# Rotary embedding by shifted copies on ScalarE, key blocks projected feature-major alone, index scores one projection later

## What was changed

- `rotate` and its banks and matrices are gone. ScalarE copies the unrotated block partition group by partition group to its shifted place in a buffer (`TA` or the new `RVA`, which lies over the memory of `RV`, used later); the sign is in the constant `inv`, and so in the sine.
- `lin_mixed` is `lin_few`: both parts of a joined block come out feature-major in one bank, the key once. ScalarE copies the key twice, and the narrow part to `ACC`, from which `by_token` turns it with two small products on the identity.
- Index scores, and VectorE's and ScalarE's steps on them, come about one projection block later. Retention variance and mean of heads 2 and 3 come one gate block later. Some weight splits change places with ropes.

```diff
-            def lin_mixed(c, b, b2, w, xh, xl, ready=None):
+            def lin_few(c, b, n, xh, xl, ready=None):
                 for u in range(2):
                     h, l = weights(2 * where[c] + u, 4)
                     for k in range(4):
                         x = 4 * u + k
                         if ready:
                             pe.wait_ge(*nth(ready[0], ready[1][x]))
-                        mm3(b[:, 0:256], h[:, k, 0:128], l[:, k, 0:128], xh[:, x, :], xl[:, x, :], x == 0, x == 7)
-                    for a in range(2):
-                        xs = slice(a * 128, a * 128 + 128)
-                        for k in range(4):
-                            x = 4 * u + k
-                            t = mm3(b2[:, a * w:a * w + w], xh[:, x, xs], xl[:, x, xs], h[:, k, 128:128 + w], l[:, k, 128:128 + w],
-                                    x == 0 and a == 0, x == 7)
+                        t = mm3(b[0:n, 0:256], h[:, k, :], l[:, k, :], xh[:, x, :], xl[:, x, :], x == 0, x == 7)
                     t.then_inc(S("used"), 1)
+
+            def by_token(name, copied_from, w, sem):
+                b = take(pe, name)
+                evicted(pe, copied_from)
+                for a in range(2):
+                    t = mm(b[:, a * w:a * w + w], ACC[64:64 + w, a * 128:a * 128 + 128], ident[64:64 + w, 64:64 + w], a == 0, a == 1)
+                t.then_inc(S(sem), 1)
...
             lin_fm(("w2iq", 1), [take(pe, ("iq", 1))], H0, L0)
-            rotate(0, ("iq", 0), TR[0], 2, 0)
-            lin_mixed(("w2ik", 0), take(pe, "ik"), take(pe, "ikw"), 8, H1, L1, hn)
-            rotate(1, ("iq", 1), TR[1], 2, 0)
+            lin_few(("w2ik", 0), take(pe, "ik"), 72, H1, L1, hn)
             lin_fm(("w2rq", 0), [take(pe, ("rq", 0))], H1, L1)
-            rotate(2, "ik", TR[0], 1, 0)
+            lin_fm(("w2rq", 1), [take(pe, ("rq", 1))], H1, L1)
+            by_token("ikw", "ik", 8, "iw_t")
             logits_ix(0, 2)
-            lin_fm(("w2rq", 1), [take(pe, ("rq", 1))], H1, L1)
-            rotate(3, ("rq", 0), TR[1], 2, 1)
+            lin_fm(("w2rk", 0), [take(pe, ("rk", 0))], H1, L1)
             logits_ix(2, 6)
-            lin_fm(("w2rk", 0), [take(pe, ("rk", 0))], H1, L1)
-            rotate(4, ("rq", 1), TR[0], 2, 1)
+            lin_fm(("w2rk", 1), [take(pe, ("rk", 1))], H1, L1)
             logits_ix(6, 8)
-            lin_fm(("w2rk", 1), [take(pe, ("rk", 1))], H1, L1)
-            rotate(5, ("rk", 0), TR[1], 2, 1)
             lin_tm(("w2rv", 0), [take(pe, ("rv", 0))], 2, H1, L1)
-            rotate(6, ("rk", 1), TR[0], 2, 1)
...
-            lin_mixed(("w2kv", 0), take(pe, "ak"), take(pe, "av"), 64, H1, L1)
-            rotate(8, ("aq", 1), TR[0], 2, 0)
-            ret_var(2)
-            ret_mean(3)
-            rotate(9, "ak", TR[1], 1, 0)
+            lin_few(("w2kv", 0), take(pe, "ak"), 128, H1, L1)
             for h in range(4):
                 lin_fm(("w2rg", h), [take(pe, ("rg", h))], H1, L1)
                 if h == 0:
+                    ret_var(2)
+                    ret_mean(3)
+                    by_token("av", "ak", 64, "av_t")
+                elif h == 1:
                     ret_var(3)
...
+            def shifted(x, T, n, kind):
+                if x > 1:
+                    a.wait_ge(*nth("rope", x if x > 6 else x - 1))
+                A = RVA if x < 7 and x % 2 else TA
+                half = 64 if kind else 32
+                for p in range(0, 128, half):
+                    q = p + half if p // half % 2 == 0 else p - half
+                    t = a.activation(A[p:p + half, 0:n, :], T[q:q + half, 0:n, :], ACT.Copy)
+                t.then_inc(S("rot"), 1)
+
+            def rope_in_twice(x, name, c, T, w):
+                done(a, *c)
+                a.wait_ge(*nth("rope", x - 1))
+                b = bank(name)
+                a.activation(ACC[64:64 + w, :], b[64:64 + w, 0:256], ACT.Copy)
+                a.activation(T[64:128, 0, :], b[0:64, 0:256], ACT.Copy)
+                copy_out(name, T[0:64, 0, :], b[0:64, 0:256])
+                evicted(a, name)
+                shifted(x, T, 1, 0)
...
-            ahead("w2iq", 1)
-            ahead("w2ik", 0)
-            rope_in(2, "ik", ("w2ik", 0), TR[0], 1)
-            ahead("w2rq", 0)
+            through("w2rq", 0)
+            evicted(a, ("iq", 0))
+            shifted(0, TR[0], 2, 0)
+            through("w2rq", 1)
+            evicted(a, ("iq", 1))
+            shifted(1, TR[1], 2, 0)
+            rope_in_twice(2, "ik", ("w2ik", 0), TR[0], 8)
+            through("w2rk", 0)
             rope_in(3, ("rq", 0), ("w2rq", 0), TR[1], 2)
+            rope_in(4, ("rq", 1), ("w2rq", 1), TR[0], 2)
             relu_ix(0, 2)
-            ahead("w2rq", 1)
-            rope_in(4, ("rq", 1), ("w2rq", 1), TR[0], 2)
-            relu_ix(2, 6)
...
+                A = RVA if x < 7 and x % 2 else TA
+                step(v.tensor_tensor(T, A[:, 0:n, :], s, ALU.mult))
+                prev()
                 v.tensor_tensor(dst, dst, T, ALU.add).then_inc(S("rope"), 1)
...
+            norm(par("mixn"), None, H1, L1, "hn_t", "hn_h", "hn_l")
+            through("w2rq", 0)
             rope_scaled(0, ("iq", 0), ("w2iq", 0), TR[0])
-            norm(par("mixn"), None, H1, L1, "hn_t", "hn_h", "hn_l")
-            ahead("w2iq", 1)
+            rope_scaled(1, ("iq", 1), ("w2iq", 1), TR[1])
             rope_rest(0, ("iq", 0), TR[0], 2, 0, IQ[:, 0:2, :])
-            rope_scaled(1, ("iq", 1), ("w2iq", 1), TR[1])
-            lin("w2ik", 0)
+            through("w2rq", 1)
+            rope_rest(1, ("iq", 1), TR[1], 2, 0, IQ[:, 2:4, :])
+            rope_rest(2, "ik", TR[0], 1, 0, IK.unsqueeze(1))
+            through("w2rk", 0)
+            rope_rest(3, ("rq", 0), TR[1], 2, 1, RQ[:, 0:2, :])
+            rope_rest(4, ("rq", 1), TR[0], 2, 1, RQ[:, 2:4, :])
...
-            ret_var(2)
-            ret_mean(3)
             rope_rest(9, "ak", TR[1], 1, 0, AK.unsqueeze(1))
             v.wait_ge(*nth("ix_sel", 1))
             for h in range(4):
                 ahead("w2rg", h)
                 if h == 0:
+                    ret_var(2)
+                    ret_mean(3)
+                elif h == 1:
                     ret_var(3)
...
-        inv[:, c] = t[np.arange(128) % half]
+        inv[:, c] = t[np.arange(128) % half] * np.where(np.arange(128) // half % 2, f(1), f(-1))
```

More of the change, by code:

```diff
@@ L8 @@
 PARN = [8, 48, 4, 1, 4, 8, 8, 8, 8, 8, 8, 8, 8]
-CON = [("ident", 128), ("sel", 4), ("ones", 128), ("ra", 128), ("rr", 128), ("inv", 2), ("idxw", 8), ("scanm", 512),
+CON = [("ident", 128), ("sel", 4), ("ones", 128), ("inv", 2), ("idxw", 8), ("scanm", 512),
        ("glam", 256), ("pool", 2048), ("dec", 1536), ("tri", 128), ("iota", 128)]
@@ L32 @@
 at_mm at_m at_e at_d at_tr at_v at_yh
-sgy rg_l mg mg_h mg_l
+iw_t av_t sgy rg_l mg mg_h mg_l
 f2_s f2_t f2_yh f2_yl f2_yb ple_h ple_l
@@ L227, in program @@
         TR = [ar(0, 512, 2), ar(512, 512, 2)]
-        TA = ar(1024, 512, 2)
+        TA, RVA = ar(1024, 512, 2), ar(7424, 512, 2)
         IK = ar(1536, 256)
@@ L449, in program @@
         job("q_stat", 3)
-        put(("iq", 0), ("iq", 1), ("rot", 0), "ik", "ikw", ("rot", 1))
+        put(("iq", 0), ("iq", 1), "ik")
         ix_jobs = lambda *n: put(*[("ix", k) for k in n])
-        put(("rq", 0), ("rot", 2))
+        put(("rq", 0))
+        put(("rq", 1), "ikw")
         ix_jobs(0, 1)
-        put(("rq", 1), ("rot", 3))
+        put(("rk", 0))
         ix_jobs(2, 3, 4, 5)
-        put(("rk", 0), ("rot", 4))
+        put(("rk", 1))
         ix_jobs(6, 7)
-        put(("rk", 1), ("rot", 5))
-        put(("rv", 0), ("rot", 6))
+        put(("rv", 0))
         put(("rv", 1), ("rs", 0))
@@ L463, in program @@
         put(("aq", 0), ("rvar", 0), ("rm", 1), ("rw", 2), ("rs", 3))
-        put(("aq", 1), ("rot", 7), ("rvar", 1), ("rm", 2), ("rw", 3))
-        put("ak", "av", ("rot", 8), ("rvar", 2), ("rm", 3), ("rot", 9))
+        put(("aq", 1), ("rvar", 1), ("rm", 2), ("rw", 3))
+        put("ak")
         at_jobs = lambda n: put(*([("atv", (n - 3) // 2)] if n >= 3 and n % 2 else []),
@@ L470, in program @@
             if h == 0:
+                put(("rvar", 2), ("rm", 3), "av")
+            elif h == 1:
                 put(("rvar", 3))
@@ L1028, in tensor_program @@
             down_fm("f1", "f1d", 10, 11, ("f1_yl", "f1_yb"))
[L1030 to L1033, removed]
             def logits_ix(lo, hi):
@@ L1143, in tensor_program @@
             lin_fm(("w2aq", 1), [take(pe, ("aq", 1))], H1, L1)
-            rotate(7, ("aq", 0), TR[1], 2, 0)
             ret_var(1)
@@ L1576, in rope_in @@
                 copy_out(name, T[:, 0:n, :], two(bank(name))[:, 0:n, :])
+                evicted(a, name)
+                shifted(x, T, n, 3 <= x < 7)
+            def shifted(x, T, n, kind):
[14 more added lines that the diff above has]
+                copy_out(name, T[0:64, 0, :], b[0:64, 0:256])
+                evicted(a, name)
+                shifted(x, T, 1, 0)
```

(69 more changed lines are left out.)

## What the kernel has to compute

```python
def rope(t, pos):
    half = t.shape[-1] // 2
    ...
    return jnp.concatenate([t1 * cos - t2 * sin, t2 * cos + t1 * sin], axis=-1).astype(t.dtype)
...
        u = rms_norm(h, mix_norm[i])
        z = u @ w_in[i]
        (aq, ak, av, iq, ik, iw, rq, rk, rv, rg, ga, gb) = jnp.split(z, split_points, axis=-1)

        aq = rope(aq.reshape(b, s, A_HEADS, A_HEAD_DIM), positions)
        ak = rope(ak[:, :, None, :], positions)[:, :, 0, :]
        iq = rope(iq.reshape(b, s, IDX_HEADS, IDX_DIM), positions) * (IDX_DIM ** -0.5)
        ik = rope(ik[:, :, None, :], positions)[:, :, 0, :]
        iw = iw * (IDX_HEADS ** -0.5)
        y_a = dsa_attention(aq, ak, av, iq, ik, iw, n_sel)   # index scores, top 64 keys, softmax

        rq = rope(rq.reshape(b, s, R_HEADS, R_QK_DIM), positions).astype(jnp.float32)
        rk = rope(rk.reshape(b, s, R_HEADS, R_QK_DIM), positions).astype(jnp.float32)
        y_r = group_norm_heads(retention(rq, rk, rv), ret_gn[i]).astype(x.dtype) * jax.nn.silu(rg)
```

## Where the time went without the edit

| what | value |
|---|---|
| median of 3 runs | 1179.83 us (1179.48 to 1184.14) |
| profiled execution's own time | 1178.78 us |
| its span in the profile | 1176.9 us, mean granted clock 0.971 |
| PE busy | 1118.8 us (95%) |
| PEld busy | 953.7 us (81%) |
| DVE busy | 710.2 us (60%) |
| ACT busy | 499.2 us (42%) |
| chain that ended last | PE 73%, DVE 8%, ACT 2% |

### Profiler output for the unedited kernel

One profiled execution on the slowest core, in us unless ns is written; L12 is line 12 of the kernel. 1 busy time (PEld: TensorE's weight loads), 2 busy tenths in 40 slices (PEclk: granted clock), 3 DMA queues, 4 the chain that ended last, 5 costly groups with the idle time before them and its releaser, 6 DMA issues.

```text
span 1176.9 us, 19144 instructions
## 1 busy us (share of the span) xinstructions
PE 1118.8 (95%) x8016; PEld 953.7 (81%) x8016; DVE 710.2 (60%) x1125; ACT 499.2 (42%) x760; POOL 0.2 (0%) x4
## 2 busy tenths in 40 slices
PE   4899996899999999999999999999999999999997
PEld 3689886645555554999999888998889999999997
DVE  1879767423323334785865687877655776555667
ACT  3673233211111113654344543347864454444455
POOL 0000000000000000000000000000000000000000
PEclk9899988799999999999999999999999999999998
DMA  9945617899999947365544533333335545455320
GB/s 383 381 166 218 234 72 291 348 421 419 410 405 408 410 198 319 131 234 193 209 183 163 180 108 101 129 121 108 108 126 208 187 173 212 173 186 191 134 107 36
DMA packets 38154, 258.39 MB, mean 220 GB/s; under 512 B 4368, under 2 KB 5136, under 8 KB 7856
## 3 DMA queue, kind: packets, MB, share of 16 engines
q1 hardware_dynamic: 36720, 252.90, 55.8%
q10 hardware_dynamic: 1344, 4.21, 0.9%
HBM read 256.05 MB, written 1.05 MB: 218 GB/s over the span
## 4 chain that ended last, share of the span: by engine, by line
PE 73%; DVE 8%; ACT 2%; issue 2%; DVEq 0%; ACTq 0%
PE bank L525 72%; DVE wl L1782 2%; ACT wh L1242 1%; DVE xt L1832 1%; DVE hl L1849 1%; DVE acc L1844 1%; PE bank L900 0%; DVE rstd L1806 0%; PE bank L1088 0%; PE bank L858 0%; DVE arena L2000 0%; DVE acc L2039 0%; DVE raw L1821 0%; DVE early L1821 0%; DVE arena L2243 0%
## 5 line engine op out<-in xcount | busy, mean ns | idle before, releaser
L525 PE MATMUL bank<-hh,wh 128*128 128x256 f32 (+1 forms) x1256 | 366.2, 292 | 7.2 <-DVE hl L1802 3.8
L525 PE MATMUL bank<-hl,wh 128*128 128x256 f32 (+1 forms) x1256 | 361.0, 287 | 0.0
L525 PE MATMUL bank<-hh,wl 128*128 128x256 f32 (+1 forms) x1256 | 360.9, 287 | 0.2 <-issue 0.2
L1782 DVE TENSOR_TENSOR wl<-raw,wh 128x1024 fp32r<-128x1024 f32 (+4 forms) x238 | 268.7, 1168 | 82.5 <-ACT wh L1242 78.9
L1242 ACT ACTIVATE wh<-raw 128x1024 fp32r<-128x1024 f32 (+4 forms) x238 | 228.7, 1006 | 71.2 <-PE bank L525 71.2
L525 PEld LDWEIGHTS bank<-hh,wh 128*128 128x128 f32 x1256 | 243.5, 194 | 15.5 <-issue 11.9
L525 PEld LDWEIGHTS bank<-hl,wh 128*128 128x128 f32 x1256 | 243.6, 194 | 1.8 <-issue 0.5
L525 PEld LDWEIGHTS bank<-hh,wl 128*128 128x128 f32 x1256 | 243.6, 194 | 1.2
L525 PE MATMUL bank<-yh,wh 128*128 128x256 f32 x512 | 147.9, 289 | 5.2 <-DVE yl L1802 3.5
L525 PE MATMUL bank<-yh,wl 128*128 128x256 f32 x512 | 146.8, 287 | 0.0
L525 PE MATMUL bank<-yl,wh 128*128 128x256 f32 x512 | 146.8, 287 | 0.0
(11 more groups left out here) (270 smaller groups left out, 1355.4 us busy)
## 6 DMA issues: line engine op xcount, KB each, us to landing
raw<-in_gu SPq DMA_DIRECT2D x40, 1024.0 KB, 11.0
arena<-in_gu SPq DMA_DIRECT2D x24, 1024.0 KB, 9.9
raw<-in_gd SPq DMA_DIRECT2D x22, 1024.0 KB, 8.7
raw<-in_w_adt SPq DMA_DIRECT2D x14, 1024.0 KB, 6.2
raw<-in_f1g SPq DMA_DIRECT2D x11, 1024.0 KB, 4.9
raw<-in_f1d SPq DMA_DIRECT2D x11, 1024.0 KB, 4.9
raw<-in_f2g SPq DMA_DIRECT2D x11, 1024.0 KB, 4.9
raw<-in_f2u SPq DMA_DIRECT2D x11, 1024.0 KB, 4.9
```

Of the source, the lines that this page charges most:

```text
L525: return pe.matmul(o, l, m, start=start, stop=stop, skip_group_check=True)
L1782: v.tensor_tensor(WL[slot_of[U]][:, 0:n], src, WH[slot_of[U]][:, 0:n].bitcast(f32), ALU.subtract).then_inc(S("wl"), 1)
```

## A guess before measuring

TensorE was taken to bound the projections, with VectorE's weight splits next. TensorE loses 10.4 + 8.5 + 1.0 - 0.6 = 19.3 us; less 5.5 of waits, a 14 us gain: 1166 us, between 1160 and 1174.

## Measured

Run time stayed within half a per cent, down by 0.38%.

The changed kernel takes 1174.75 us (median of 22 runs, 1168.87 to 1179.21) against 1179.61 us before (median of 22, 1176.66 to 1184.14): a ratio of 0.9962, 95% interval 0.9949 to 0.9974. That is 4.9 us by the medians, where 14 were forecast; 1174.75 lies just above the range given, and the gain is under 0.5%.

A forecast was written before the change was run, and what follows sets the result against it.

The forecast's parts named there:

- What leaves TensorE: TensorE's projections: 10.4 us of key-block matmuls, 8.5 of rotations, 1.0 of waiting go, 0.6 of turns come: 19.3 us less.
- one wait of 1.05 us: TensorE ahead of the index scores: the wait should go because the scores now come a projection later.
- Early give-back: Behind the norm after the key block: TensorE waits some 2 us for a late weight split, then 1 to 2 us.
- the next step: VectorE in the stretch shortened to some 91 us: 95% busy, so 1 to 2 us more of waits likely.
- The step that failed: Shortened projection stretch: VectorE 95% busy, 1 to 2 us more of waits; ScalarE has room for about 19 us of copies.
- has room before 795 us: ScalarE in the projections, busy 45.04 of 110.00 us: it can take about 19 us of copies.
- The case that the forecast made against itself: At each of ten ropes the ScalarE, VectorE, ScalarE chain delays weight splits by 2 us: 20 us back, ending at 1181 us.
- the likely case: Whole kernel: TensorE loses 19.3 us, 5.5 are given back, net gain 14 us, 1166 us predicted.

The follow-up runs named there:

- the second trace of before: The unchanged kernel before, run once more for a second trace: 1179.6 us against 1179.68, ratio 0.9997 (0.9978 to 1.0017).

## Looking back

### Why the prediction was wrong in its size

The forecast was a gain of 14 us, and 4.9 were measured.

**What leaves TensorE.** The forecast took 10.4 us of token-major small matmuls, 8.5 us of rotation products and one wait of 1.05 us off TensorE, and put two turns on at 0.3 us each. That is what happened: busy time fell from 1118.8 to 1101.8 us, and the first turn took 0.54 us.

**Early give-back.** The forecast gave back 3 to 4 us for two weight splits that VectorE makes late behind the norm. Measured: two waits of 1.27 and 1.01 us and 0.5 us on the norm's last pieces, 2.8 us, close to the forecast. (With the 1 to 2 us of the next step the terms add up to 4 to 6 us, where the sum took 5.5.) VectorE's order behind the norm also takes half of the joined blocks' gain when they are changed alone: that kernel took 1174.25 us against 1178.47, since 5.06 us of wait for VectorE's scaling stood where 5.2 us of matmuls had been.

**The step that failed.** The forecast set aside 1 to 2 us for VectorE, by its busy share, and let ScalarE off with the words that it "has room before 795 us". ScalarE had room: 62.8 busy us of 110. What it lacked was a free order. At the last three ropes a shifted copy of ScalarE waits for VectorE's rope to free the one buffer, VectorE's next rope waits for ScalarE, and everything behind each stands still: a root, squares, a weight split and the eviction of the attention key. **This chain of ScalarE and VectorE through one buffer is the main cause of the small gain.** TensorE waits 1.74 + 4.47 us there and starts the first attention product at 783.5 us. With these three ropes turned on TensorE again, at 2.4 us more of its time, the kernel took 1166.94 us against 1178.47; with all copies kept and only one more buffer, 1170.38 us against the same 1178.47. With the order of the neighbouring steps put back and the copies kept it stayed at 1172.41 against 1179.68, the wait merely standing at another product. The shifted copies and the new order without the joined blocks gained nothing that the runs can show (ratio 0.9998, 0.9970 to 1.0027), although they take 8.5 us of products off TensorE.

The Trainium skill, page "TensorE: Matmul & The Clock Gate", section "Architectural detail: the array is 16× 32×32, not 1× 128×128", says that ScalarE and VectorE take their instructions strictly first in, first out. The trace agrees: the key that TensorE had finished at about 769 us left its bank at 777.1 us, behind work that itself waited 3.11 and 3.34 us.

**The case that the forecast made against itself.** It named this chain, ScalarE copy, VectorE rope, ScalarE copy, but priced it at 2 us for each of ten ropes, which gave 1181 us, and put nothing of it into the likely case. At the first seven ropes, with two buffers, TensorE has no wait for it beyond the late splits; at the last three, with one buffer, it waited 6.2 us.

**What was in no term.** There was a wait of 1.8 us ahead of the first retention values, for which the profile names no releaser. VectorE, without a gap in top-k steps and splits from 722 us on, ended the product by the decay at 735.56, and TensorE began at 735.66, so the top-k steps that moved with the index scores are the likely reason. The wait was in all four other kernels that have the new order of the index scores, and not in the three traces without it. The waits ahead of the attention turns grew by 1.2 us, from 2.9 in the second trace of before to 4.1. And there was the clock. Of the stretch from the statistic's sum ahead of the mixer to the next such sum, 20.6 us ran at half clock (10.3 and 6.7 by the windows at 0.51 and 0.52, and 3.6 by a clock of 0.91 from 720 to 740 us), against 13.4 in the second trace of before, with a cost of at most half the difference, 3.6 us, and less for the part in which TensorE stood still.

**The sum.** Of the stretch, against the second trace of before: work -10.4 - 8.5 + 1.1 = -17.8 us; waits 14.9 against 3.9, +11.0 us; clock 0 to +3.6 us; together -6.8 to -3.2. (The waits are those of the two traces' lists but for two that stand in both, on `acc` and `yl`.) Measured: 281.83 - 285.26 = -3.4 us in the stretch, -4.9 us in the medians. Where the forecast gave back 5.5 us, the waits alone gave back 12.0: 2.8 behind the norm, 6.2 at the last ropes, 1.8 and 1.2.

The clock's part shows in all runs and not only in one trace: the mean granted clock of the whole program is 0.971 over the 22 runs of the changed kernel and 0.974 over the runs of before beside the experiments; with the last three ropes on TensorE it is 0.975 and with one more buffer 0.974 (4 runs each), with the order put back 0.972 (9). In the changed kernel each of the three half-clocked parts begins in a wait or right behind one: about 735.9 us behind 1.79 us, 780.2 within the wait of 4.47 and 797.2 within one of 3.12. With the last three ropes on TensorE, or with one more buffer, the clock is back at the level of before. Of the 9.5 us by which the ropes on TensorE shorten the stretch, 6.5 are waits and 2.4 are paid for the products, which leaves an estimated 5.4 for the clock. That the waits lower the clock is likely from all this and not shown, since half clock also falls where TensorE waits for nothing (below).

### What to carry to other kernels

When work is moved off a full engine to two half-idle ones, don't price it by their busy shares: walk their fixed order, and ask at each hand-over which buffer must be free and what stands behind it. Count the buffers at the last steps as at the first: seven ropes with two buffers cost TensorE no wait of this kind here, and three with one cost 6 us. And a matmul that seems to be waste may be the cover under which another engine catches up: ask what it hides before booking its removal as a gain.

### What the runs showed of the hardware

- A matmul of 8 columns took as much of TensorE's time as one of 64: 24 of either kind took 2.60 us from start to start (686.21 to 688.81 and 779.50 to 782.10 us in the kernel before), 0.11 us each, next to 0.12 for 256 columns.
- A copy of ScalarE over 32 partitions by 512 took 0.64 us (2.55 for four), as long as one over 64 (1.27 for two), and a copy of 128 by 512 out of a bank took 0.60. Moving a block in four pieces costs four whole copies.
- The granted clock halved while TensorE was fully busy: in the second trace of before from 685.4 to 695.6 us, TensorE busy 10.20 of 10.20 us at 0.50. Ahead of it, from 676 to 685 us, it was busy 9.00 of 9.00 us at full clock. The Trainium skill, page "TensorE: Matmul & The Clock Gate", section "What's actually happening", puts the half clock down to an idle engine and says that activity releases it. In the changed kernel the clock did fall within a long wait (4.47 us; 0.51 from 780.0 to 790.5 us); in this trace it fell without one, so a wait isn't its only cause.
